# Mixers of a six-layer network: other places for convolutions, gated tiles, a pooling panel, clearing, a lower bound and a split

### Which function is being tuned?

```python
def hgrn_lower_bound(lb_raw, layer):
    p = jax.nn.softmax(lb_raw.astype(jnp.float32), axis=0)
    return jnp.cumsum(p, axis=0)[layer] - p[0]

def hgrn2_mixer(x, w_in, gnorm_w, w_out, lb):
    ...
    f = lb + (1.0 - lb) * jax.nn.sigmoid(f_pre.astype(f32))
    k = 1.0 - f
    ...

def pool_mixer(x, w_in, w_group, scale, w_out):
    u = (x @ w_in).astype(f32).reshape(B, S, POOL_GROUPS, POOL_GROUP_DIM)
    ...
        mean = (cs - lag) / count[None, :, None]
        outs.append(mean - u[:, :, g_idx])
    p = jnp.stack(outs, axis=2)
    y = jnp.einsum('bsgc,gcd->bsgd', p, w_group.astype(f32))
    y = y * scale.astype(f32).reshape(POOL_GROUPS, POOL_GROUP_DIM)
    return y.reshape(B, S, D_MODEL).astype(x.dtype) @ w_out

def rg_lru(x, w_a, b_a, w_x, b_x, lam):
    r = jax.nn.sigmoid(...)
    i = jax.nn.sigmoid(...)
    log_a = RG_LRU_C * r * jax.nn.log_sigmoid(lam.astype(jnp.float32))
    a = jnp.exp(log_a)
    u = jnp.sqrt(-jnp.expm1(2.0 * log_a)) * (i * x.astype(jnp.float32))
    ...                                    # h_t = a_t h_(t-1) + u_t

def recurrent_mixer(h, w_in, conv_w, conv_b, w_a, b_a, w_x, b_x, lam, w_out):
    gate, xr = jnp.split(h @ w_in, 2, axis=-1)
    gate = jax.nn.gelu(gate, approximate=True)
    xr = causal_conv(xr, conv_w, conv_b)
    return (rg_lru(xr, w_a, b_a, w_x, b_x, lam) * gate) @ w_out
```

### Which lines change?

- Recurrent mixer: on ScalarE the first tap of a panel's convolution, on VectorE the convolution's other taps, come one panel earlier. VectorE multiplies each half's gated tiles right behind that half's scan, and reads the last gate panel ahead of the second scan. TensorE takes the first output rows of panel 0, which need two gated pairs, before it waits for the last gate panel's read, then goes on in half panels.
- Pooling: the constants and clearing move behind the reads of the first two panels; the means of the second group move behind the read of the last panel.
- HGRN: the score tiles are cleared at the same early place. The lower bound, for the second HGRN mixer alone, is worked out in the first feed-forward sublayer.
- All mixers' openings: the split of the sixth panel moves from behind the third panel's read (ScalarE: its copy) to ahead of it, behind the second panel's hook. It exists where the sixth panel is split: in both HGRN mixers, in attention and in the hybrid.

```diff
...
                     return
-                first_tap(p - 1)
+                first_tap(p - 1 if p == 1 else p)
                 if p == 1:
+                    first_tap(1)
                     act.wait_ge(sem("log1p_w"), s["ls0"] + 1)
...
             read_out(xseg, s, after_first=lambda: rstd(rpre[:, :], 2 * s["n"]), hook=hook)
-            first_tap(3)
             nc.scalar.preload_act_table_set("sigmoid_and_others")
...
                     log1p_quotient(dve, *(rec_col[:, r, :] for r in range(3)))
-                if p >= 2:
-                    conv(p - 2)
+                conv(p - 1)
                 if p == 2:
...
             read_out(s["segs"][0], s, lambda p: R_X[:, 2 * p:2 * p + 2, :], hook=hook)
-            conv(2)
             conv(3)
...
                 v.tensor_tensor(R_I[:, q, :], R_I[:, q, :], R_TH[:, q, :], ALU.mult)
+                if t == 1:
+                    gate_in(3)
                 dve.drain()
...
                 dve.drain()
-            gate_in(3)
-            for p in range(4):
-                dve.wait_ge(sem("rec_gelu"), p + 1)
-                q = slice(2 * p, 2 * p + 2)
-                v.tensor_tensor(R_A[:, q, :], R_R[:, q, :], R_GATE[:, q, :], ALU.mult).then_inc(sem("rec_gated"), 1)
+                for p in (2 * t, 2 * t + 1):
+                    dve.wait_ge(sem("rec_gelu"), p + 1)
+                    q = slice(2 * p, 2 * p + 2)
+                    v.tensor_tensor(R_A[:, q, :], R_R[:, q, :], R_GATE[:, q, :], ALU.mult).then_inc(sem("rec_gated"), 1)
             read_out(s["segs"][4], s)
...
                 gate_panel(s["segs"][3].g0 + p - 1, p)
+            begin, rows, rest = out_products
+            begin(s, 0)
+            begin(s, 1)
+
+            def gated(k):
+                pe.wait_ge(sem("rec_gated"), k // 2 + 1)
+
+            pe.wait_ge(sem("rec_gate_out"), 3)
+            rows(s, R_A, range(4), ((0, 0), (0, 1)), range(KD), gated)
             pe.wait_ge(sem("rec_gate_out"), 4)
-            out_products(s, R_A, lambda k: pe.wait_ge(sem("rec_gated"), k // 2 + 1))
+            rows(s, R_A, range(4), ((1, 0), (1, 1)), range(KD), gated)
+            rows(s, R_A, range(4, KD), ((0, 0), (0, 1)), range(KD), gated)
+            rows(s, R_A, range(4, KD), ((1, 0), (1, 1)), range(KD), gated)
+            rest(s, R_A)
...
-            for g in range(4):
-                v.tensor_scalar(P_RC[:, 4 + g, :], steps[:, :], float(2 ** (g + 1)), None, ALU.min)
-            v.memset(P_U[:, :, 0:PAD], 0.0)
-            for w in P_W:
-                v.memset(w[:, :, 0:PAD], 0.0)
-            dve.drain()
-            v.reciprocal(P_RC[:, 0:4, :], P_RC[:, 4:8, :])
+            def windows():
+                for g in range(4):
+                    v.tensor_scalar(P_RC[:, 4 + g, :], steps[:, :], float(2 ** (g + 1)), None, ALU.min)
+                v.memset(P_U[:, :, 0:PAD], 0.0)
+                for w in P_W:
+                    v.memset(w[:, :, 0:PAD], 0.0)
+                dve.drain()
+                v.reciprocal(P_RC[:, 0:4, :], P_RC[:, 4:8, :])
...
                     means(3)
-                elif p >= 2:
-                    means(4 - p)
-
-            read_out(s["segs"][0], s, lambda p: P_U[:, 6 - 2 * p:8 - 2 * p, PAD:PAD + T], hook=hook)
+                elif p == 3:
+                    means(2)
+                    means(1)
+
+            read_out(s["segs"][0], s, lambda p: P_U[:, 6 - 2 * p:8 - 2 * p, PAD:PAD + T], hook=hook, early=windows)
             means(0)
...
                 if name == "sigmoid":
-                    if s["layer"] > 0 and j == 0:
-                        act.wait_ge(sem("lower_bound_shifted"), 1)
-                        nc.scalar.activation(lbw[:, :, 0:4], lbw[:, :, 0:4], ACT.Exp).then_inc(sem("lower_bound_exp"), 1)
                     act.wait_ge(sem("hgrn_projected"), n)
...
-            if s["layer"] > 0:
-                rows = vec[:, :, VEC_LB:VEC_LB + 4]
-                v.tensor_reduce(lbw[:, :, 4:5], rows, AX_X, ALU.max)
-                dve.drain()
-                v.tensor_tensor(lbw[:, :, 0:4], rows, lbw[:, :, 4:5].to_broadcast([P, KD, 4]), ALU.subtract
-                                ).then_inc(sem("lower_bound_shifted"), 1)
-
-            def lower_bound():
-
...
+            def cleared():
+                for j in range(2):
+                    v.memset(hg("at", j), 0.0)
...
                     if s["layer"] > 0:
-                        if j == 0:
-                            lower_bound()
-                            dve.drain()
                         for h in range(2):
...
             def hook(p):
-                if p == 0:
-                    for j in range(2):
-                        v.memset(hg("at", j), 0.0)
                 steps_of(p)
...
                     gated(3)
-            read_out(s["segs"][0], s, hg_dst, hook=hook)
+            read_out(s["segs"][0], s, hg_dst, hook=hook, early=cleared)
             read_out(s["segs"][1], s)
...
                 rstd(rpre[:, :], 2 * s["n"])
+                if s["n"] == 0:
+                    act.wait_ge(sem("lower_bound_shifted"), 1)
+                    nc.scalar.activation(lbw[:, :, 0:4], lbw[:, :, 0:4], ACT.Exp).then_inc(sem("lower_bound_exp"), 1)
                 nc.scalar.preload_act_table_set("silu_and_others")
...
                         copy_corr(banks_of(seg, p), (p + seg.first_half) % 2)
-                    if after_first is not None and p <= 2:
+                    if after_first is not None and p < 2:
                         split(seg.g0 + p + AHEAD - 1)
...
                             hook(1)
+                            split(seg.g0 + AHEAD + 1)
                     elif hook is not None:
...
-            def open_input(seg, s):
+            def open_input(seg, s, early=None):
...
                         split(seg.g0 + AHEAD - 1)
+                if early is not None:
+                    early()
                 dve.wait_ge(sem("rstd_ready"), 2 * s["n"] + 1)
...
-            def read_out(seg, s, dst=None, hook=None):
+            def read_out(seg, s, dst=None, hook=None, early=None):
...
                 if opening:
-                    open_input(seg, s)
+                    open_input(seg, s, early)
                 for p in range(seg.wide, seg.panels - closing):
...
                         e.then_inc(sem(signal), 1)
-                    if opening and p in (0, 2):
-                        split(seg.g0 + p // 2 + AHEAD)
-                    if not opening or p >= 2:
+                    if p != 1 or not opening:
                         split(seg.g0 + p + AHEAD)
...
                         hook(p)
+                    if p == 1 and opening:
+                        split(seg.g0 + p + AHEAD)
+                dve.drain()
+
+            def lower_bound(layer):
+
+                dve.wait_ge(sem("lower_bound_exp"), 1)
+                v.tensor_reduce(lbw[:, :, 4:5], lbw[:, :, 0:4], AX_X, ALU.add)
+                v.tensor_reduce(lbw[:, :, 5:6], lbw[:, :, 1:layer + 1], AX_X, ALU.add)
+                dve.drain()
+                v.reciprocal(lbw[:, :, 4:5], lbw[:, :, 4:5])
+                dve.drain()
+                v.tensor_tensor(lbw[:, :, 4:5], lbw[:, :, 4:5], lbw[:, :, 5:6], ALU.mult)
+                dve.drain()
+                v.tensor_scalar(lbw[:, :, 5:6], lbw[:, :, 4:5], -1.0, 1.0, ALU.mult, ALU.add)
                 dve.drain()
...
             split(2)
+            rows = vec[:, :, VEC_LB:VEC_LB + 4]
+            v.tensor_reduce(lbw[:, :, 4:5], rows, AX_X, ALU.max)
+            dve.drain()
+            v.tensor_tensor(lbw[:, :, 0:4], rows, lbw[:, :, 4:5].to_broadcast([P, KD, 4]), ALU.subtract
+                            ).then_inc(sem("lower_bound_shifted"), 1)
...
                         distances()
+                        lower_bound(3)
                     read_out(s["segs"][1], s)
...
-            def out_products(s, x, ready):
-                out_begin(s, 0)
-                out_begin(s, 1)
-                out_rows(s, x, range(KD), ((0, 0), (0, 1), (1, 0)), range(KD), ready)
-                out_rows(s, x, range(KD), ((1, 1),), range(KD), ready)
-                out_rest(s, x)
-
-
             pe.wait_ge(sem("constants_ready"), 1)
...
                 else:
-                    last = (out_begin, out_rows, long_out if s["kind"] == HYB else out_rest) if s["kind"] != REC else out_products
-                    PE_MIX[s["kind"]](pe, s, products, down_products, last, first_of, column_sums, keep_clock)
+                    PE_MIX[s["kind"]](pe, s, products, down_products, (out_begin, out_rows, long_out if s["kind"] == HYB else out_rest),
+                                      first_of, column_sums, keep_clock)
...
```

More of the change, by code:

```diff
@@ L865, in dve_hgrn @@
             it, n0 = s["it"], 4 * s["it"]
-            if s["layer"] > 0:
-                rows = vec[:, :, VEC_LB:VEC_LB + 4]
-                v.tensor_reduce(lbw[:, :, 4:5], rows, AX_X, ALU.max)
-                dve.drain()
```

(10 more changed lines are left out.)

### Where does the old version spend its time?

The page is one execution under the profiler, slowest core; times in us unless marked ns, Lnnn a source line. Parts: engine busy times, 40 slices in busy tenths (PEclk is TensorE's granted clock), DMA queues, the critical chain, the costliest instruction groups (busy, mean ns, idle before and its releaser), DMA issues.

```text
span 3138.6 us, 44746 instructions
## 1 busy us (share of the span) xinstructions
PE 3089.7 (98%) x18100; PEld 2700.5 (86%) x18100; DVE 2185.3 (70%) x2635; ACT 1681.6 (54%) x2069; POOL 4.1 (0%) x22
## 2 busy tenths in 40 slices
PE   9999999999999999999999999999999999999998
PEld 8888888888888888788888888888888888888887
DVE  7768675867586775685867877586874675857674
ACT  6566654645464654454556665464642554546553
POOL 0000000000000000000000000000000000000000
PEclk9999999999999999999999999999999999999999
DMA  6543454554355454455454345455432454554453
GB/s 233 188 175 135 148 189 174 190 191 157 121 188 188 175 188 175 146 190 188 175 188 163 133 155 190 166 201 188 161 135 108 161 188 163 200 188 160 149 188 121
DMA packets 75356, 534.78 MB, mean 170 GB/s; under 512 B 8480, under 2 KB 8608, under 8 KB 10784
## 3 DMA queue, kind: packets, MB, share of 16 engines
q1 hardware_dynamic: 75168, 532.07, 47.7%
HBM read 530.99 MB, written 1.05 MB: 170 GB/s over the span
## 4 chain that ended last, share of the span: by engine, by line
PE 91%; DVE 5%; DVEq 2%; ACT 1%; issue 1%; DMA 0%; POOL 0%; POOLq 0%; ACTq 0%; SPq 0%
PE pp L2016 18%; PE pp L2015 18%; PE pp L2017 9%; PE pp L2014 9%; PE pp L2178 5%; PE pp L2039 4%; PE pm L2016 4%; PE pm L2015 4%; PE pp L2041 2%; PE pm L2017 2%; PE pp L2009 2%; PE pp L2007 2%; PE pm L2014 2%; PE pp L2008 2%; PE pp L2069 2%; PE pp L2221 1%
## 5 line engine op out<-in xcount | busy, mean ns | idle before, releaser
L1779 DVE TENSOR_TENSOR wlo<-raw,whi 128x2048 fp32r<-128x2048 f32 x461 | 1053.8, 2289 | 412.0 <-ACT whi L1583 411.5
L1583 ACT ACTIVATE whi<-raw 128x2048 fp32r<-128x2048 f32 x461 | 879.2, 1911 | 274.3 <-DMA raw<-weights 273.5
L2016 PE MATMUL pp<-xs,whi 128*128 128x512 f32 x2296 | 916.2, 399 | 7.2 <-DVE tsum L1859 6.9
L2015 PE MATMUL pp<-xs,whi 128*128 128x512 f32 x2296 | 908.3, 396 | 0.0
L2014 PE MATMUL pp<-xs,wlo 128*128 128x256 f32 x2296 | 639.2, 278 | 0.0
L2017 PE MATMUL pp<-xs,wlo 128*128 128x256 f32 x2296 | 636.9, 277 | 0.0
L1673 ACT ACTIVATE corr<-pp 128x512 f32<-128x512 f32 x335 | 199.3, 595 | 618.6 <-PE pp L2015 592.4
L2014 PEld LDWEIGHTS pp<-xs,wlo 128*128 128x128 f32 x2296 | 431.0, 188 | 104.8
L2017 PEld LDWEIGHTS pp<-xs,wlo 128*128 128x128 f32 x2296 | 431.8, 188 | 96.6
L2016 PEld LDWEIGHTS pp<-xs,whi 128*128 128x128 f32 x2296 | 435.9, 190 | 19.4 <-DVE tsum L1859 16.8
L2015 PEld LDWEIGHTS pp<-xs,whi 128*128 128x128 f32 x2296 | 430.3, 187 | 0.0
(11 more groups left out here) (362 smaller groups left out, 4128.3 us busy)
## 6 DMA issues: line engine op xcount, KB each, us to landing
raw<-weights SPq DMA_DIRECT2D x503, 1024.0 KB, 4.8
raw<-weights SPq DMA_DIRECT2D x8, 256.0 KB, 6.8
h<-x_by_feature SPq DMA_DIRECT2D x4, 256.0 KB, 6.2
out<-h SPq DMA_DIRECT2D x4, 256.0 KB, 2.5
vec<-vectors SPq DMA_DIRECT2D x1, 264.0 KB, 2.8
lamrow<-diff_lambda SPq DMA_DIRECT2D x1, 128.0 KB, 11.3
skiprow<-ssm_d SPq DMA_DIRECT2D x1, 8.0 KB, 11.6
```

Source lines behind the costliest of these rows:

```text
L1583: nc.scalar.activation(whi[:, slot, :], raw[:, slot, :], ACT.Copy).then_inc(sem("weights_hi"), 1)
L1779: v.tensor_tensor(wlo[:, slot, :], raw[:, slot, :], whi[:, slot, :].bitcast(F32), ALU.subtract).then_inc(sem("weights_lo"), 1)
L2015: return mm(bank, whi[:, slot, c:c + P], x_k, start=False, stop=stop)
L2016: mm(bank, whi[:, slot, c:c + P], x_k, start=start, stop=False)
```

### What were the times without the change?

| | |
|---|---|
| Time, median of 3 runs | 3140.07 us (3138.79 to 3140.62) |
| The profiled execution: its time, its span | 3140.28 us, 3138.6 us |
| PE busy | 3089.7 us (98%) |
| PEld busy | 2700.5 us (86%) |
| DVE busy | 2185.3 us (70%) |
| ACT busy | 1681.6 us (54%) |
| Chain that ended last: PE, DVE, its queue, ACT | 91%, 5%, 2%, 1% |
| Transfers | 534.78 MB, mean 170 GB/s |

### What was expected?

TensorE, busy for 98% of the span, was taken to set the time. Gains of 3.8 + 2.0 + 3.4 + 4 = 13.2 us, less about 2 us of new waits, left 11 us: 3129 us, range 3122 to 3136 us.

### Did it help?

The kernel needs nearly the same time, 0.24% less.

The changed kernel takes 3131.49 us (median of 8 runs, 3130.54 to 3133.23) against 3140.26 us before (8 runs, 3138.77 to 3141.0): a ratio of 0.9976, 95% interval 0.9967 to 0.9984.

What follows compares the result with a forecast made beforehand.

Steps and rivals of the forecast that it cites:

- Recurrent mixer: forecast 5.8 us: Recurrent mixer: 2.5 us gated-tile wait and 1.3 us of clock go; convolutions one panel earlier save 2.0 us.
- Pooling: forecast 3.4 us: Pooling: 1.7 us of wait and 1.7 us of clock go; 1 us of wait for the scaled tile stays.
- The clock as a cost of its own: Behind the pooling and gated-tile waits the granted clock is lower, losing 1.7 us and 1.3 us of time.
- of the 6.9 us I count 4: Input-panel read waits: 4 of 6.9 us won; 2.1 us wait in second HGRN opening, where clearing, lower bound, split leave.
- The named rival: Mixers' openings: sixth panel's split finds its weights not landed, stalls four by 2.1 us each, 3148 us; slower 0.03.
- New waits: forecast 2 us: No place named: about 2 us come back as new waits, since VectorE's work is moved, not removed.

### Why was the prediction right, and where a step of it failed?

The change made the kernel 8.8 us faster (3140.26 to 3131.49 us). The main cause is that TensorE, which is busy for 98% of the span, waits less in two mixers, and that two of the removed waits had also cost it half of its clock for some 3 us each, 1.7 and 1.5 us of time: the recurrent sublayer fell from 97.3 to 91.2 us and the pooling sublayer from 69.2 to 65.6 us, 9.7 us together. A part of the change that lost time, the early split of the sixth panel, took back what the lower bound and the clearing had saved in the HGRN mixers.

- **Recurrent mixer: forecast 5.8 us, measured 6.1 us.** The forecast took 2.5 us of wait for the gated tiles, 1.3 us of clock behind it and 2.0 us of wait for the convolutions. With the convolutions alone put back the sublayer took 93.1 us, so they are worth 1.9 us, which leaves 4.2 us for the order of gated tiles and output rows. The clock's share was 1.5 us by a run of the kernel before in which filler products, whose results nobody uses, kept TensorE at work during this wait, a little more than forecast.
- **Pooling: forecast 3.4 us, measured 3.6 us.** With the last panel read ahead of the means the 2.7 us wait went, 1 us more of waiting for the scaled tile came, and the clock stayed at 1.00. With the means alone put back the sublayer was at 69.1 us: without this order, the early place of constants and clearing gains nothing.
- **The clock as a cost of its own: shown.** In the kernel before, with filler products put into TensorE's two waits and nothing else changed, pooling got 1.7 us and the recurrent mixer 1.5 us shorter, at a granted clock of 1.00 where 0.59, 0.74 and 0.50 had stood; the kernel took 3136.54 us.
- **The step that failed: "of the 6.9 us I count 4".** Of the 6.9 us in which TensorE waits for the read of an input panel, the forecast took 4 us as won, and counted the early split among the things that leave the path of the mixers' openings. The second HGRN got 1.8 us shorter, but the first HGRN 0.5 us and the hybrid 1.3 us longer: together nothing. With the split alone put back the kernel took 3129.09 us, 2.4 us less, and the three sublayers were 0.7, 0.9 and 1.4 us shorter (0.6 us went into the first feed-forward sublayer, which this edit leaves alone). So the clearing saved 0.4 us in the first HGRN (150.90 to 150.49 us), clearing and lower bound 2.5 us in the second (153.99 to 151.49 us), and the split's new place cost 3.0 us. It leaves the read of the fourth panel, and stands ahead of the read of the third, on both engines: in the hybrid ScalarE copied the third panel 2.4 us after a step of the second panel began, where it had been 0.6 us, VectorE idled 2.59 us for the split, and a wait of TensorE of 3.3 us came of it. The forecast priced the openings by TensorE's waits, but in the hybrid's opening VectorE set the pace: its idle time there rose by 1.3 us, from 1.61 to 2.92 us, as the sublayer did. The half clock behind TensorE's long wait was little of the price (some 0.3 us at most), as with the split put back the clock fell as well (0.79 and 0.64 in two stretches of 3 us) and the hybrid took 246.42 us, against 246.53 us before.
- **The named rival was right on the place and wrong on the cause.** It had the sixth split stall the openings because its weights had not landed. In the traces of the hybrid and of both HGRN mixers the split starts with no wait for a transfer; it is its place in the order that costs.
- **New waits: forecast 2 us, about 1.2 us found outside the openings.** The first feed-forward sublayer is 0.6 us longer and the one ahead of the recurrent mixer 0.4 us, with a few tenths elsewhere. In the four traces with the lower bound in the first sublayer it took 192.35 to 192.95 us, in the two without it 191.67 and 191.78; that the lower bound makes the 0.6 us was not tried by itself, and the cause of the 0.4 us stays open.

The sum of the measured terms is 6.1 + 3.6 + 0.0 - 1.2 = 8.5 us, where 13.2 - 2 = 11 us were forecast; nearly all of the difference is the 4 us of the openings, which came out as nothing, against smaller new waits and slightly larger gains in the two other mixers. The 2 us for new waits had been worked out from no row; that they came out 0.8 us smaller, and so hid a part of the miss, is luck.

### What carries over to other kernels?

Where one engine is busy nearly all the time, read its few waits in the trace and the granted clock behind each: a wait of 2.5 us cost about 4 us here, and filling it got the clock's part back even with the data no earlier. That holds where TensorE sets the pace: in the hybrid's opening, which VectorE paced, a stretch at half clock left the sublayer's time as it was. Before a step is moved forward on an engine that works in a fixed order, look at what it will stand ahead of: a split taken away from the fourth panel's read was put ahead of the third's, and cost 3.0 us. Undo each part of a bundled change alone and read it in its own stage: here one part of a change that won 8.8 us had to go for it to win more.

### What was not expected of the hardware?

Equal waits did not cost the same clock. In the kernel before, TensorE waits 1.95 us in the hybrid, and the clock stays at 1.00 behind it, as it does from 1718.2 to 1724 us, behind the 2.1 us wait in the second HGRN mixer. With the split put back in the changed kernel it waits 1.95 us at the same product, and the clock is 0.79 and 0.64 in the 3 us stretches from 2244 and 2247 us. TensorE's own records in the hybrid, of the kernel before with the stretch behind the first of them, and then of the kernel with the split put back:

```profile
2250.73 0.50 PE L2016 MATMUL pp<-xs,whi 128*128 128x512 f32 x1 [1.95 <-DVE tsum L1859]
2262.61 0.50 PE L2016 MATMUL pp<-xs,whi 128*128 128x512 f32 x1 [0.45 <-DVE tsum L1859]
...
2251.00:2254.00 3.00, 3.00 (x19) 2.60 (x19) 3.00 (x3) 3.00 (x5) 0.00 (x0) 1.00 0.68 287
```

```profile
2245.66 0.75 PE L2029 MATMUL pp<-xs,whi 128*128 128x512 f32 x1 [1.95 <-DVE tsum L1851]
```

The Trainium skill, on the page "TensorE: Matmul & The Clock Gate" (Part 1, "What's actually happening"), states that the clock has two levels and that its switching is not tied to the kernel's start, so that the same kernel can show different slow stretches. The traces agree: a stretch that lies within one level reads 0.50 or 1.00 here, and the same wait had a slow stretch in one trace and none in the other. The hybrid still took 246.42 us there, against 246.53 us without the slow stretch. The sixth panel shows why, in ScalarE's copy and VectorE's read of it, first in the kernel before and then with the split put back:

```profile
2256.61 0.60 ACT L1673 ACTIVATE corr<-pp 128x512 f32<-128x512 f32 x1 [0.92 <-PE pp L2015]
2261.87 0.68 DVE L1859 TENSOR_TENSOR tsum<-pp,corr 128x512 f32<-128x512 f32 x1
```

```profile
2253.11 0.60 ACT L1662 ACTIVATE corr<-pp 128x512 f32<-128x512 f32 x1 [2.49 <-PE pp L2028]
2256.79 0.68 DVE L1851 TENSOR_TENSOR tsum<-pp,corr 128x512 f32<-128x512 f32 x1
```

Counted from the sublayer's start (2215.95 and 2210.88 us), the copy comes 1.57 us later behind the slow stretch, at 42.23 instead of 40.66 us, but VectorE reads the panel at 45.9 us in both. VectorE was busy with other steps until then, and TensorE spent at half clock the time in which it otherwise waits: its later waits of 0.45 and 0.6 us are gone. What decides on which side a wait of about 2 us falls was not tried.
